# A decoder layer on eight cores: row sums one chunk sooner, tiles evicted as finished, index queries inside the last chunk, query scaling ahead of the mask

**Profile.** One profiled execution on the slowest core, in us unless ns is written; L12 is line 12 of the kernel. 1 busy time (PEld: TensorE's weight loads), 2 busy tenths in 40 slices (PEclk: granted clock), 3 DMA queues, 4 the chain that ended last, 5 costly groups with the idle time before them and its releaser, 6 DMA issues.

```text
span 240.6 us, 3768 instructions; the slowest of 8 cores (234.5 to 240.6 us)
## 1 busy us (share of the span) xinstructions
PE 225.4 (94%) x1325; PEld 199.4 (83%) x1325; DVE 181.9 (76%) x331; ACT 123.2 (51%) x233; POOL 174.5 (73%) x161
## 2 busy tenths in 40 slices
PE   7699999999999999999899999953999999999994
PEld 6488888999689899999789989943788888999773
DVE  0499996249999999999999999999459895551122
ACT  2665583054566776536583749960525464522210
POOL 1589559879986996999997877899999998000020
PEclk9889999999999999999999999996559999999999
DMA  5999823853543354232334532661783996011002
GB/s 110 278 319 236 263 76 77 143 153 90 131 114 94 104 147 103 80 96 78 103 105 157 143 98 68 109 216 31 233 204 107 256 264 221 0 33 57 0 0 87
DMA packets 16899, 31.18 MB, mean 130 GB/s; under 512 B 2401, under 2 KB 9074, under 8 KB 16626
## 3 DMA queue, kind: packets, MB, share of 16 engines
q1 hardware_dynamic: 16882, 30.96, 46.8%
HBM read 30.43 MB, written 0.52 MB: 129 GB/s over the span
## 4 chain that ended last, share of the span: by engine, by line
DVE 48%; PE 43%; issue 4%; DMA 2%; ACT 1%; SPq 0%; DVEq 0%; ACTq 0%
DVE relus L1068 17%; PE ps L382 9%; PE ps L383 8%; PE ps L384 8%; PE ps L675 5%; PE ps L654 4%; DVE a_tok L1075 3%; DVE cand L1088 3%; DVE ksq L1029 3%; DVE scores L1058 2%; DVE xu_lo L1141 2%; PE ps L718 2%; PE ps L644 2%; PE ps L677 2%; DMA x_raw<-in_xT 2%
## 5 line engine op out<-in xcount | busy, mean ns | idle before, releaser
L1252 POOL TENSOR_TENSOR own_lo<-raw,own_hi 128x384 fp32r<-128x384 f32 (+2 forms) x40 | 52.8, 1335 | 11.7 <-ACT own_hi L795 11.3
L1068 DVE TENSOR_SCALAR_CACHE_REDUCE relus<-scores,cand 128x1024 uint8<-128x1024 f32 x32 | 40.6, 1269 | 0.0
L795 ACT ACTIVATE own_hi<-raw 128x384 fp32r<-128x384 f32 (+2 forms) x40 | 22.9, 579 | 14.0 <-PE ps L384 8.0
L675 PE MATMUL ps<-kd,xu_hi 128*128 128x384 f32 x56 | 21.2, 429 | 6.5 <-DVE xu_lo L1141 6.3
L382 PE MATMUL ps<-wa_hi,hT_hi 128*128 128x468 f32 x64 | 24.7, 385 | 1.9 <-DVE hT_lo L1012 1.9
L383 PE MATMUL ps<-wa_lo,hT_hi 128*128 128x468 f32 x64 | 24.8, 387 | 0.0
L384 PE MATMUL ps<-wa_hi,hT_lo 128*128 128x468 f32 x64 | 24.6, 384 | 0.0
L1141 DVE SCALAR_TENSOR_TENSOR xu_lo<-xu_raw,rstd,xu_hi 128x512 fp32r<-128x512 f32 x14 | 18.9, 1357 | 5.7 <-ACT xu_hi L846 5.7
L1012 DVE SCALAR_TENSOR_TENSOR hT_lo<-x_raw,norm_g,hT_hi 128x512 fp32r<-128x512 f32 x16 | 15.0, 936 | 8.3 <-ACT hT_hi L764 8.3
L1361 POOL TENSOR_TENSOR wo_lo<-wo_raw,wo_hi 128x1024 fp32r<-128x1024 f32 x8 | 20.4, 2545 | 0.7
L382 PE MATMUL ps<-wg_hi,hT_hi 128*128 128x288 f32 x64 | 19.3, 301 | 0.3 <-PE ps L384 0.2
(11 more groups left out here) (240 smaller groups left out, 675.1 us busy)
## 6 DMA issues: line engine op xcount, KB each, us to landing
x_raw<-in_xT SPq DMA_DIRECT2D x16, 256.0 KB, 5.5
raw<-in_w_own SPq DMA_DIRECT2D x16, 256.0 KB, 2.7
wo_raw<-in_w_out SPq DMA_DIRECT2D x8, 512.0 KB, 5.4
xu_raw<-in_x SPq DMA_DIRECT2D x14, 256.0 KB, 5.6
raw<-in_w_a SPq DMA_DIRECT2D x8, 234.0 KB, 4.8
raw<-in_w_own SPq DMA_DIRECT2D x8, 224.0 KB, 2.7
raw<-in_w_own SPq DMA_DIRECT2D x8, 192.0 KB, 2.5
raw<-in_w_gv SPq DMA_DIRECT2D x8, 192.0 KB, 2.5
```

Source lines behind the costliest of these rows:

```text
L675: mm(bank[c][:, 0:2 * GKW], xu_hi[:, i % 2, tiles(c)], flat(kd[:, t, :, :]), start=first, stop=final, skip_group_check=True)
L795: run(own_hi[m % RING][:, 0:own_width(m)], raw[:, i % RAW, 0:own_width(m)], ACT.Copy).then_inc(own_rounded, 1)
L1068: link(vec.tensor_scalar(out=seen[:, 0:S], in0=scores[:, :], scalar1=threshold, scalar2=None, op0=op, op1=ALU.add, accum_out=cnt[:, :]))
L1252: gp.tensor_tensor(own_lo[m % RING][:, 0:width], raw[:, (NSHARED + m) % RAW, 0:width], own_hi[m % RING][:, 0:width].bitcast(F32), ALU.subt ...
```

**Timings so far.**

- timed runs: 247.4 us median of 3 (243.3 to 257.63)
- profiled execution: 242.32 us, span of its slowest core 240.6 us
- spans of cores 0 to 7: 234.7, 239.3, 240.6, 240.0, 234.5, 240.6, 234.9, 237.9 us
- mean granted clock, cores 0 to 7: 0.971, 0.957, 0.957, 0.956, 0.978, 0.936, 0.971, 0.964
- TensorE busy (slowest core): 225.4 us, 94%
- VectorE busy: 181.9 us, 76%
- GpSimd busy: 174.5 us, 73%
- ScalarE busy: 123.2 us, 51%
- chain that ended last: VectorE 48%, TensorE 43%

**Computes.**

```python
h = rms_norm(x, norm_g)
proj = h @ w_in        # aq ak av az iq ik iw pu pz gq gk gv gg gz
# indexer: 4 heads x 64, one shared key; 256 keys are kept per query
s = relu(einsum('bqhd,bsd->bqhs', iq, ik))
score = einsum('bqhs,bqh->bqs', s, iw * 4 ** -0.5)      # -inf where not causal
_, idx = top_k(score, 256)
# A: attention, 6 heads x 64, over the kept keys
q = rms_norm(aq, att_q_gain) * 64 ** -0.5
k = rms_norm(ak, att_k_gain)
ya = softmax(q . k[idx]) @ v[idx] * silu(az)
# B: trailing window means, a linear map for each group
yb = pool_mixer(pu, pool_w, pool_scale) * silu(pz)
# C: gated linear attention, 4 heads, d_k 48, d_v 96
glog = log_sigmoid(gg @ gla_w_gate + gla_b_gate) / 16
yc = rms_norm(gla_chunked(gq, gk, gv, glog), gla_out_gain) * silu(gz)
out = x + concat([ya, yb, yc]) @ w_out
```

**Modification.** The matmuls of the row sums come in chunk 6 of the first pass and not in chunk 7, into another bank. The index queries and the transposes of index keys and queries stand between the tiles of chunk 7, and ScalarE evicts in that order. The indexer products of the four heads come in a row, ahead of the first shared tile. The squares of the last four key tiles are made by ScalarE at once, and VectorE sums them inside the binary search (after step 2). The key transposes and what hangs on them stand one slot later. The query scaling stands ahead of the last count and the mask. kT_lo and the second round of decays change places with what stood about them. The small constants are loaded five weight chunks sooner.

Left out here: the lines that only name the new buffer and the new semaphore.

```diff
...
 RAW, RING, XRAW = 3, 3, 4
-NORMS_IN = {1: (0, 1), 2: (2, 3), 4: (4, 5), 6: (6, 7)}
-NORM_AT = (4, 5, 7, 8, 12, 13, 16, 17)
+NORMS_IN = {1: (0, 1), 2: (2, 3), 3: (4, 5), 5: (6, 7)}
+SUM_AT = 2
+NORM_AT = (5, 6, 8, 9, 12, 13, 16, 17)
...
-        place([("sp_r", [P, T, GKW], F32, XS + 18432)])
+        place([("ksq_late", [P, T // 2, AW], F32, XS + 5120), ("sp_r", [P, T, GKW], F32, XS + 18432)])
...
             sp.dma_start(w_iq[:, :, :], d["w_iq"]).then_inc(iq_in, 16)
-            for i in range(K, 2 * K):
+            for i in range(K, K + 3):
                 load_w(i)
...
                 sp.dma_start(dst, d[name]).then_inc(const_in, 16)
+            for i in range(K + 3, 2 * K):
+                load_w(i)
             for i in range(2 * K, 3 * K):
...
+            def index_queries():
+                pe.wait_ge(a_kept, 1)
+                pe.wait_ge(wiq_split, 1)
+                for k in range(K):
+                    last = three(bank[0][:, 0:IH * IDIM], hT_hi[:, k, tiles(OWN)], hT_lo[:, k, tiles(OWN)], wiq_hi[:, k, :],
+                                 wiq_lo[:, k, :], k == 0, k == K - 1)
+                last.then_inc(iq_made, 1)
+            def turn_index_keys(half):
+                pe.wait_ge(const_in, SMALL)
+                pe.wait_ge(a_kept, 4 * half + 4)
+                for i in range(4):
+                    last = nc.tensor.transpose(bank[2 + half][0:IGW, tiles(i)], a_tok[:, 4 * half + i, 0:IGW], ident)
+                last.then_inc(ikgT_made, 1)
+            def turn_index_queries():
+                pe.wait_ge(iq_kept, 1)
+                pe.wait_ge(a_kept, 2)
+                for h in range(IH):
+                    last = nc.tensor.transpose(bank[1][0:IDIM, tiles(h)], iq_tok[:, h * IDIM:(h + 1) * IDIM], ident)
+                last.then_inc(iqT_made, 1)
             for k in range(K):
...
                 for t in range(T):
+                    if k == K - 2 and t == T - 1:
+                        pe.wait_ge(ms_ready, 1)
                     if t % 4 == 0:
...
                         last.then_inc(a_made, 1)
-                    if k == K - 1 and t == 0:
+                    if k == K - 2 and t == T // 2 - 1:
...
                         for u in range(T):
-                            last = mm(bank[0][:, SSC + u:SSC + u + 1], sq_sum[:, tiles(u)], ones[:, :], start=False, stop=(u == T - 1),
+                            last = mm(bank[T - 1][:, SSC + u:SSC + u + 1], sq_sum[:, tiles(u)], ones[:, :], start=False, stop=(u == T - 1),
                                       skip_group_check=True)
                         last.then_inc(ss_made, 1)
-            pe.wait_ge(a_kept, 1)
-            pe.wait_ge(wiq_split, 1)
-            for k in range(K):
-                last = three(bank[0][:, 0:IH * IDIM], hT_hi[:, k, tiles(OWN)], hT_lo[:, k, tiles(OWN)], wiq_hi[:, k, :], wiq_lo[:, k, :],
-                             k == 0, k == K - 1)
-            last.then_inc(iq_made, 1)
-            pe.wait_ge(const_in, SMALL)
-            for t in range(T):
-                pe.wait_ge(a_kept, max(t + 1, 4))
-                last = nc.tensor.transpose(bank[2 + t // 4][0:IGW, tiles(t % 4)], a_tok[:, t, 0:IGW], ident)
-                if t % 4 == 3:
-                    last.then_inc(ikgT_made, 1)
-            pe.wait_ge(iq_kept, 1)
-            pe.wait_ge(a_kept, T)
-            for h in range(IH):
-                last = nc.tensor.transpose(bank[4][0:IDIM, tiles(h)], iq_tok[:, h * IDIM:(h + 1) * IDIM], ident)
-            last.then_inc(iqT_made, 1)
+                    if k == K - 1 and t == T // 2 - 1:
+                        index_queries()
+                        turn_index_keys(0)
+                    if k == K - 1 and t == T - 3:
+                        turn_index_queries()
+            turn_index_keys(1)
...
-            def dots(h):
+            def dots(h, half):
                 pe.wait_ge(iq_split, 1)
-                pe.wait_ge(ik_split, 2)
+                pe.wait_ge(ik_split, half + 1)
                 if h >= 2:
                     pe.wait_ge(dots_relu, h - 1)
-                for half in range(2):
-                    cols = slice(512 * half, 512 * half + 512)
-                    last = three(bank[(6, 4)[h % 2] + half], iq_hi[0:IDIM, h, :], iq_lo[0:IDIM, h, :], ik_hi[0:IDIM, cols],
-                                 ik_lo[0:IDIM, cols], True, True)
-                last.then_inc(dots_made, 1)
-            shared_tile(0, 0, K - 2)
-            dots(0)
-            dots(1)
-            shared_tile(0, K - 2, K)
-            dots(2)
-            pe.wait_ge(gg_kept, 2)
-            own_chunk(0)
-            dots(3)
-            own_chunk(1)
+                cols = slice(512 * half, 512 * half + 512)
+                last = three(bank[(6, 4)[h % 2] + half], iq_hi[0:IDIM, h, :], iq_lo[0:IDIM, h, :], ik_hi[0:IDIM, cols],
+                             ik_lo[0:IDIM, cols], True, True)
+                if half == 1:
+                    last.then_inc(dots_made, 1)
+            for half in range(2):
+                dots(0, half)
+                dots(1, half)
+            for h in range(2, IH):
+                dots(h, 0)
+                dots(h, 1)
+            shared_tile(0)
             for s in range(SLOTS):
...
                     shared_tile(s, 0, 2)
-                    own_chunk(OWN_FIRST[s])
+                    pe.wait_ge(gg_kept, 2)
+                    for m in range(OWN_FIRST[s] + 1):
+                        own_chunk(m)
                     gate_logits(0)
...
                     gate_logits(s)
-                if 5 <= s <= 10:
-                    turn_keys(s - 5)
+                if 6 <= s <= 11:
+                    turn_keys(s - 6)
                 if s == 7:
...
             run(flat(wiq_hi[:, :, :]), flat(w_iq[:, :, :]), ACT.Copy).then_inc(wiq_rounded, 1)
-            act.wait_ge(rstd_ready, 1)
-            for t in range(T):
+            r_own = rstd[:, OWN:OWN + 1]
+            def keep_first(t):
                 act.wait_ge(a_made, t + 1)
...
-            r_own = rstd[:, OWN:OWN + 1]
+            def round_index_keys(half):
+                act.wait_ge(ikgT_made, half + 1)
+                run(ik_hi[0:IDIM, 512 * half:512 * half + 512], bank[2 + half][0:IDIM, :], ACT.Copy).then_inc(ik_rounded, 1)
+            act.wait_ge(rstd_ready, 1)
+            for t in range(T // 2):
+                keep_first(t)
             act.wait_ge(iq_made, 1)
             run(iq_tok[:, :], bank[0][:, 0:IH * IDIM], ACT.Copy, scale=r_own).then_inc(iq_kept, 1)
-            for half in range(2):
-                act.wait_ge(ikgT_made, half + 1)
-                run(ik_hi[0:IDIM, 512 * half:512 * half + 512], bank[2 + half][0:IDIM, :], ACT.Copy).then_inc(ik_rounded, 1)
+            round_index_keys(0)
+            for t in range(T // 2, T - 2):
+                keep_first(t)
             act.wait_ge(iqT_made, 1)
-            run(flat(iq_hi[0:IDIM, :, :]), bank[4][0:IDIM, :], ACT.Copy).then_inc(iq_rounded, 1)
+            run(flat(iq_hi[0:IDIM, :, :]), bank[1][0:IDIM, :], ACT.Copy).then_inc(iq_rounded, 1)
+            for t in range(T - 2, T):
+                keep_first(t)
+            round_index_keys(1)
...
                 run(relus[:, h % 2, :], flat(ps[:, a:a + 2, :]), ACT.Relu).then_inc(dots_relu, 1)
-                if h < RING:
-                    round_own(h)
+                if h == 2:
+                    round_own(0)
+            for m in range(1, RING):
+                round_own(m)
+            act.wait_ge(dots_added, IH)
+            run(ksq_late[:, :, :], a_tok[:, T // 2:T, IGW + IH:WA], ACT.Square).then_inc(k_squared, 1)
...
                 z = bank[6 + r % 2][:, 0:2 * GKW]
-                if r == 0:
-                    act.wait_ge(k_summed, 1)
                 run(flat(sp_r[:, 2 * r:2 * r + 2, :]), z, ACT.Relu, scale=-1.0)
...
                     act.sem_inc(own_kept, 1)
-                if 6 <= s <= 11:
-                    keep_keys(s - 6)
+                if 7 <= s <= 12:
+                    keep_keys(s - 7)
                 if s == 8:
...
                     run(flat(tri_r[:, :, :]), const[:, CTF:CTF + 2 * P], ACT.Copy).then_inc(tri_ready, 1)
-                if s in (11, 13):
-                    keep_suffix(s - 11)
-                    keep_suffix(s - 10)
+                if s in (12, 13):
+                    keep_suffix(2 * s - 24)
+                    keep_suffix(2 * s - 23)
                 if s == 10:
...
             dve.wait_ge(ss_made, 1)
-            vec.tensor_scalar(rtmp[:, :], bank[0][:, SSC:SSC + T], 1.0 / D, EPS, ALU.mult, ALU.add).then_inc(ms_ready, 1)
+            vec.tensor_scalar(rtmp[:, :], bank[T - 1][:, SSC:SSC + T], 1.0 / D, EPS, ALU.mult, ALU.add).then_inc(ms_ready, 1)
...
-            for t in range(T // 2):
-                sum_keys(t)
-            dve.wait_ge(const_in, SMALL)
-            dve.wait_ge(iq_made, 1)
-            vec.memset(ikgT[GP:GP + 32, :], 1.0).then_inc(ones_ready, 1)
-            for half in range(2):
```

(74 more changed lines are left out.)

**Predicted.** The prediction took VectorE's work up to xu_lo, for which TensorE waits, as the bound: 6 us won become a wait, some 3 us are added, 240.6 plus 3, about +1%. It expected 248 us, between 241 and 255.

**Outcome.** Run time went up by 2.8%.

| | before | changed |
|---|---|---|
| median of the timed runs | 245.64 us (4 runs, 243.3 to 257.63) | 250.76 us (4 runs, 249.84 to 266.27) |
| ratio to before, 95% interval | | 1.0282 [1.0219, 1.0345] |
| profiled execution | 242.32 us | 250.98 us |
| span of the slowest core | 240.6 us | 249.2 us |
| spans of cores 0 to 7, us | 234.7, 239.3, 240.6, 240.0, 234.5, 240.6, 234.9, 237.9 | 249.2, 245.9, 245.5, 246.0, 246.0, 244.5, 244.0, 245.9 |

A forecast was written before the change was run, and what follows sets the result against it.

The forecast's parts named there:

- What bounds the stage: On core 2, TensorE runs out of work near 160 us and waits for VectorE's xu_lo; VectorE's work sets the end.
- The scaling waits for the clearing: Query scaling after the search (end near 133 us) waits for GpSimd's clearing of qs, ks and kd7, ending near 141 us.
- one more own_lo: GpSimd's clearing, at 134.3 us in slot 11, moves to slot 12 behind another own_lo and ends near 141 us.
- The scores 8 us sooner: VectorE's four scores, without row sums between them, end near 65 us instead of 73.0.
- From scaling to the end of xu_lo, 28 us: VectorE's 16.5 us from before, plus 10 us of count and mask and kT_lo's 1.60; xu_lo ends near 169 us.
- The early stalls that go: On cores whose clock fell near 65 us, early stalls vanish, but this only lengthens TensorE's wait for xu_lo.
- The sum: Whole kernel: 240.6 us plus 3, or about +1%.
- The 248 us: Expected time of the changed kernel, given after earlier timed runs of 243.3 to 257.63 us.
- within 2%: Outcome that the changed kernel's time stays within 2% of before: chance 0.52, against 0.28 for slower by over 2%.
- The named way to the other side: Clearing in time, xu_lo some 4 us sooner, no late clock fall: about 237 us; faster by over 2% had chance 0.20.

**Why the prediction was right in kind and too small.**

The cause of the slower kernel: two of the moves delay VectorE on its way to xu_lo, for which TensorE stands still. The first is the query scaling ahead of the mask. It needs qs, ks and kd7 cleared, and GpSimd's clearing came a slot later, so VectorE waited 9.2 us with the mask still to make. The second is that qT_lo and kT_lo stand ahead of the second round of decays and of xu_lo. With the scaling alone put back behind the mask the kernel went from 1.0282 of the time before to 1.0092; with both put back it went to 0.9763 [0.9642, 0.9885]. So the two moves cost 5.2% together, and the rest of the change was worth 2.4% (1.2 to 3.6%).

- **What bounds the stage.** I said that TensorE runs out of work near 160 us and waits for xu_lo. That held: in the changed kernel it waited 9.7 us for it on cores 0 and 2, and 10.1 on core 4.
- **The scaling waits for the clearing.** Forecast: the search ends at 133 us, the clearing at 141, a wait of 8 us. Measured on core 2: 135.5, 144.6 and 9.2 us. The mechanism was right, with the weight chunk that is loaded only after the last key transposes. The term "one more own_lo" was too small: transposes at 138.2, chunk issued at 138.6, in ScalarE's hands at 141.85, own_lo done at 143.8. Nearly all of what was missing on core 2 is here: xu_lo was to end near 169 us and ended near 172.2, and the clearing was 3.6 us late.
- **The scores 8 us sooner.** This step missed. They ended at 69.5 us on core 2, 3.5 us sooner than 73.0. TensorE's products in a row reached ScalarE and VectorE with gaps: TensorE waited 0.83 us for the last a_tok tiles and 0.57 us for a relu, and the last index key part was split off at 60.7 us. It hardly mattered, since what was won went into the 9.2 us anyway.
- **From scaling to the end of xu_lo, 28 us.** It took 27.5 us (144.69 to about 172.2), and that it came out so close is in part luck. I took over the 16.5 us of the kernel before and added the new order at kT_lo's own 1.60 us. With only the order put back the same stretch took 23.6 us (144.04 to about 167.7), so the order cost 3.9 us: 1.5 are kT_lo, and most of the rest is a decay product that took 2.49 us beside GpSimd's kT_lo, and 0.50 us where it stood in the old order. Two misses cancelled, the order priced too low and the rest of the stretch too high. On the kernel before, the new order alone cost 1.7%. And I did not see that qT_lo can wait for a late ScalarE result with the decays, which could fill that wait, behind it: in the changed kernel it hardly does (no wait on core 2, 1.1 us on core 3), since VectorE is late itself, but with the scaling put back the wait was 5.7 us on core 2.
- **The early stalls that go.** I took it that the fall of the clock near 65 us would vanish. It came on all eight cores of the changed kernel (0.50 to 0.77 from 65 to 70 us), where before four had it. TensorE on core 2 came to its wait at 162.8 us in place of 160.0.
- **The sum.** I took 240.6 plus 3. Core 2 went from 240.6 to 245.5, but the end is set by the slowest core. Cores 0, 4 and 6 had ended at 234.5 to 234.9; cores 0 and 4 had waited 1.7 us in all for xu_lo. They now wait like all others and end at 249.2, 246.0 and 244.0. The slowest core went up by 8.6 us in the profile, the timed median by 5.1. The 248 us don't follow from the sum: 3 us on the profiled 242.32 are 245.3, and on the median then known, 247.4, they are 250.4.

The range held the time, but I gave "within 2%" the larger chance. What failed is a size: 3 us for what was 4.9 us on core 2's span, through the clearing that came at 144.6 us and not at 141. The named way to the other side (about 237 us if the clearing comes in time and no clock falls late) is close to what the kernel did once both moves were undone: 237.41 us, with one core of eight still losing its clock late in the profiled execution. That took the old order of decays, qT_lo and xu_lo as well, which the named way didn't ask for.

**What to carry to other kernels.**

Before moving work ahead on an engine that works in order, look up each thing it waits for in the trace and find the latest one; a helper's trivial clearing, moved by one slot in the same change, held up the whole search's result. Work that waits for nothing (the decays) belongs ahead of work that waits for another engine (qT_lo). And when undoing one move brings only part of the time back, look at the trace for the wait that has come up behind it before judging the move: here the second one gave more than the first, 3.3% after 1.9%.

**What the runs showed of the hardware.**

**A core that waited 1.8 us ended 6.8 us later.** With both moves undone, seven cores waited 1.2 to 1.7 us for xu_lo, in two pieces of 1.1 us at most, and have a mean granted clock of 0.978 each, with 1.00 from 160 to 190 us on the two that I read there (cores 0 and 2). Core 6 waited 1.8 us in one piece:

```profile
PE ps L689 <- DVE xu_lo L1177: 1.8, 1, 1.8
170.00:175.00 5.00, 5.00 (x15) 3.67 (x15) 3.15 (x5) 1.85 (x3) 4.71 (x5) 0.50 0.46 166
```

It ran at 0.50 from 170 to 175 us, and ended 6.8 us after the median of the seven (238.5 against 231.7). That is one execution; what it was in that wait that let the clock fall was not tried. Work did not bring the clock back at once either: in the changed kernel core 2 was busy for 5.00 of 5.00 us from 175 to 180 and from 180 to 185 us, and both stretches stood at 0.50, the 1.2 GHz level; from 185 to 190 us it stood at 0.96. The Trainium skill, page "TensorE: Matmul & The Clock Gate", Part 1, says that the default state is throttled and that activity releases it. This trace agrees, with 0.50 behind the 9.7 us of standing still and 0.96 after the work.

**A GpSimd instruction can hold VectorE up.** With the scaling put back, the same decay product took 0.35 us on core 2 at 149.91 us, when GpSimd did nothing (its next instruction began at 150.74), and 2.50 us at 161.14, while GpSimd's kT_lo ran:

```profile
160.31 3.11 POOL L1375 TENSOR_TENSOR kT_lo<-kT,kT_hi 128x1024 fp32r<-128x1024 f32 x1 [0.18 <-POOL gate L1369]
```

That row ends at 163.42 us and VectorE's product at 163.64. The Trainium skill, page "SBUF — State Buffer", section "Who interferes with whom", says that a VectorE instruction with two SBUF inputs contends with a GpSimd instruction that reads SBUF, that the shared port pair is an exclusive lock, and that issue order decides which engine blocks. These rows agree: VectorE's product was issued second and ended 0.2 us after GpSimd's kT_lo. GpSimd makes two kT_lo in this stage, and the decays and VectorE's kT_lo fall beside them, so where a block falls, ahead of xu_lo or behind it, is part of what an order costs.
